# Window attention: another order of scores, transposes and outputs, and other PSUM banks for the outputs

## What was changed

On TensorE the scores of a unit are no longer issued all four first, in the order 2, 3, 0, 1, but two at a time in the order 0 to 3, each pair followed by two transposes of the unit three steps back. VectorE follows the same order: after two `swa_reduce` comes one `swa_keep`, and `swa_limits` stands behind all of them. The outputs `swa_o` move from the banks of scores 0 and 1 to the banks of transposed tiles 2 and 3. The banks of `b_out` follow. The low and high parts of block 1 are made one step later. In the second half of `b_out`, `tile_major` goes from 2 to 0.

```diff
--- before.py
+++ after.py
@@ -30,7 +30,6 @@
 SWA_JOBS = SWA_H // SWA_KV // 2
 SWA_PT, SWA_OUT = 3, 5
 SWA_BUFFERS = 3
-SWA_ORDER = (2, 3, 0, 1)
 MLA_H, NOPE, ROPE = 4, 128, 64
 Q_LAT, KV_LAT = 384, 256
 DIFF_H = 4
@@ -186,20 +185,25 @@
     for t in range(NT):
         jobs.put(near[t], "b_in", 3, t)
     for v in range(2, SWA_UNITS + SWA_PT - 1):
-        for i in SWA_ORDER if v < SWA_UNITS else ():
-            jobs.put(far[i], "swa_s", v, i)
-        for i in range(SWA_JOBS) if v >= SWA_PT else ():
-            jobs.put(near[i], "swa_pT", v - SWA_PT, i)
-        for half in range(2) if v >= SWA_OUT and v % 2 else ():
-            jobs.put(far[half], "swa_o", (v - SWA_OUT) // 2, half)
+        for i in range(SWA_JOBS):
+            if v < SWA_UNITS:
+                jobs.put(far[i], "swa_s", v, i)
+            if i % 2 and v >= SWA_PT:
+                for c in range(2):
+                    jobs.put(near[c], "swa_pT", v - SWA_PT, i - 1 + c)
+        if v >= SWA_OUT and v % 2:
+            for half in range(2):
+                jobs.put(near[2 + half], "swa_o", (v - SWA_OUT) // 2, half)
     for t in range(NT):
-        for i in range(SWA_JOBS) if t == 1 else ():
-            jobs.put(near[i], "swa_pT", SWA_UNITS - 1, i)
-        for half in range(2) if t == 2 else ():
-            jobs.put(near[half], "swa_o", NT - 1, half)
-        jobs.put(far[(t + 2) % NT], "b_out", 0, t)
+        if t == 1:
+            for i in range(SWA_JOBS):
+                jobs.put(near[i], "swa_pT", SWA_UNITS - 1, i)
+        if t == 2:
+            for half in range(2):
+                jobs.put(near[2 + half], "swa_o", NT - 1, half)
+        jobs.put(far[t], "b_out", 0, t)
     for t in range(NT):
-        jobs.put(near[(t + 2) % NT], "b_out", 1, t)
+        jobs.put(near[t], "b_out", 1, t)
     jobs.skip(NT)
     for k in range(KD):
         jobs.add("xT_c", k)
@@ -995,10 +999,12 @@
                     swa_scores(v, i)
             swa_input(3)
             for v in range(2, SWA_UNITS + SWA_PT - 1):
-                for i in SWA_ORDER[::2] if v < SWA_UNITS else ():
-                    swa_scores(v, i)
-                for i in range(SWA_JOBS) if v >= SWA_PT else ():
-                    swa_turned(v - SWA_PT, i)
+                for i in range(0, SWA_JOBS, 2):
+                    if v < SWA_UNITS:
+                        swa_scores(v, i)
+                    if v >= SWA_PT:
+                        swa_turned(v - SWA_PT, i)
+                        swa_turned(v - SWA_PT, i + 1)
                 if v >= SWA_OUT and v % 2:
                     swa_output((v - SWA_OUT) // 2)
 
@@ -1014,8 +1020,7 @@
 
             for half in range(2):
                 project([("b_out", half, t) for t in range(NT)], [("b_out", half, p) for p in range(4)],
-                        (o_hi["b_out"], o_lo["b_out"], 0), True, BANK, tile_major=4 if half == 0 else 2,
-                        ahead=last_tile if half == 0 else lambda t: None)
+                        (o_hi["b_out"], o_lo["b_out"], 0), True, BANK, tile_major=4 if half == 0 else 0, ahead=last_tile)
 
 
             stream_transposes("xT_c", c_xn, 2)
@@ -1560,17 +1565,18 @@
             for v in range(SWA_UNITS + SWA_PT + 1):
                 if v == 2:
                     swa_sum(1)
+                for i in range(SWA_JOBS):
+                    if v < SWA_UNITS:
+                        swa_reduce(v, i)
+                    if i % 2 and SWA_PT <= v < SWA_UNITS + SWA_PT:
+                        swa_keep(v - SWA_PT, i - 1)
                 if v < SWA_UNITS:
-                    for i in range(SWA_JOBS) if v < 2 else SWA_ORDER:
-                        swa_reduce(v, i)
                     swa_limits(v)
-                for i in range(0, SWA_JOBS, 2) if SWA_PT <= v < SWA_UNITS + SWA_PT else ():
-                    swa_keep(v - SWA_PT, i)
-                if v == SWA_UNITS:
-                    for half in range(4):
-                        swa_low(half // 2, half % 2)
                 if 1 <= v <= SWA_UNITS and v != 2:
                     swa_sum(v - 1)
+                if SWA_UNITS <= v <= SWA_UNITS + 1:
+                    for half in range(2):
+                        swa_low(v - SWA_UNITS, half)
                 if v >= SWA_OUT and v % 2:
                     q = (v - SWA_OUT) // 2
                     for half in range(2):
@@ -2297,8 +2303,8 @@
                     swa_exps(v)
                 if v == SWA_UNITS:
                     gated_high(0)
+                if v == SWA_UNITS + 1:
                     gated_high(1)
-                if v == SWA_UNITS + 1:
                     gated_high(2)
             gated_high(3)
             high_parts(split_at["c_in", 0, 0] + 2)
```

## The program it belongs to

```python
def swa_layer(x, g_norm, w_in, g_q, sinks, w_out, k_band, v_band, bias, mask):
    b, s, _ = x.shape
    nb = s // BLOCK                                   # 512 // 128 = 4
    proj = rmsnorm(x, g_norm) @ w_in                  # 1024 -> 2048
    q, gate = jnp.split(proj, [SWA_Q_WIDTH], axis=-1)
    q = rmsnorm(q.reshape(b, nb, BLOCK, SWA_KV_HEADS, SWA_GROUP, SWA_HEAD_DIM), g_q)
    scores = jnp.einsum('bnqkgd,bnjkd->bnkgqj', q, k_band).astype(jnp.float32)
    scores = scores * (SWA_HEAD_DIM ** -0.5) + bias[None, None]
    scores = jnp.where(mask[None, :, None, None], scores, -jnp.inf)
    sink = sinks.astype(jnp.float32).reshape(1, 1, SWA_KV_HEADS, SWA_GROUP, 1, 1)
    m = jnp.maximum(jnp.max(scores, axis=-1, keepdims=True), sink)
    p = jnp.exp(scores - m)
    p = p / (jnp.sum(p, axis=-1, keepdims=True) + jnp.exp(sink - m))
    o = jnp.einsum('bnkgqj,bnjkd->bnqkgd', p.astype(v_band.dtype), v_band)
    o = o.reshape(b, s, SWA_Q_WIDTH) * jax.nn.silu(gate)
    return x + o @ w_out
```

## The kernel as it stood

| what | value |
|---|---|
| time, median of 3 | 2047.55 us (2047.37 to 2049.25) |
| span of the profiled execution | 2045.8 us |
| TensorE matmul busy | 1963.6 us (96%) |
| VectorE busy | 1431.5 us (70%) |
| GpSimd busy | 911.9 us (45%) |
| ScalarE busy | 473.2 us (23%) |
| mean granted TensorE clock | 0.992 |

### Its profile

The page is one execution under the profiler, slowest core; times in us unless marked ns, Lnnn a source line. Parts: engine busy times, 40 slices in busy tenths (PEclk is TensorE's granted clock), DMA queues, the critical chain, the costliest instruction groups (busy, mean ns, idle before and its releaser), DMA issues.

```text
span 2045.8 us, 27110 instructions
## 1 busy us (share of the span) xinstructions
PE 1963.6 (96%) x9952; PEld 1439.2 (70%) x9952; DVE 1431.5 (70%) x3051; ACT 473.2 (23%) x998; POOL 911.9 (45%) x661
## 2 busy tenths in 40 slices
PE   7999999999989999999999999999999999998995
PEld 6888875878867875689886676666666666665663
DVE  3673125333273567639999999999999999987766
ACT  4123223233473326622221010100101010010100
POOL 4254432426543753423524455454545545453332
PEclk9999999999999999999999999999999999999998
DMA  9566422525201411124368999999999999999996
GB/s 253 153 219 206 148 93 93 173 74 175 83 12 46 129 41 52 42 90 155 127 239 355 421 421 422 422 421 422 415 421 416 416 416 416 412 421 421 415 422 228
DMA packets 92625, 527.05 MB, mean 258 GB/s; under 512 B 10048, under 2 KB 14576, under 8 KB 42992
## 3 DMA queue, kind: packets, MB, share of 16 engines
q1 hardware_dynamic: 49680, 246.95, 32.5%
q0 software_dynamic: 37440, 270.55, 32.4%
q10 hardware_dynamic: 5408, 8.34, 2.0%
HBM read 518.46 MB, written 7.34 MB: 257 GB/s over the span
## 4 chain that ended last, share of the span: by engine, by line
DMA 26%; DVE 21%; PE 15%; POOL 5%; issue 3%; ACT 1%; DVEq 0%; POOLq 0%; ACTq 0%
DMA ring<-in_peer_uv,consts 13%; DMA work<-in_peer_uv,consts 13%; PE ps L833 9%; DVE tables L2066 3%; DVE ring L2041 2%; DVE work L2041 2%; POOL ring L2636 2%; POOL work L2636 2%; DVE hT L2066 1%; DVE tmp L2091 1%; PE ps L1109 1%; PE ps L862 1%; DVE work L1824 1%; DVE work L1817 1%; DVE ring L2023 1%
## 5 line engine op out<-in xcount | busy, mean ns | idle before, releaser
L1242 PE MATMUL ps<-work,tmp 128*128 128x512 f32 x1008 | 450.7, 601 | 21.8 <-DVE tmp L2091 21.7
L1217 PE MATMUL ps<-hT,work 128*128 128x256 f32 x2048 | 466.0, 382 | 0.0
L1217 PEld LDWEIGHTS ps<-hT,work 128*128 128x128 f32 x2048 | 385.6, 190 | 75.5 <-issue 29.6
L2547 POOL TENSOR_TENSOR w_lo<-ring,w_hi 128x1024 fp32r<-128x1024 f32 (+2 forms) x116 | 274.2, 2370 | 337.0 <-ACT w_hi L2159 336.8
L1242 PEld LDWEIGHTS ps<-work,tmp 128*128 128x128 f32 x1008 | 191.4, 192 | 247.4 <-issue 215.5
L2636 POOL DMA_INDIRECT ring<-in_peer_uv,consts x128 | 234.8, 1834 | 256.7 <-DVE tables L2066 228.4
L2636 POOL DMA_INDIRECT work<-in_peer_uv,consts x128 | 228.3, 1784 | 264.5 <-DVE tables L2066 214.1
L2159 ACT ACTIVATE w_hi<-ring 128x1024 fp32r<-128x1024 f32 (+2 forms) x116 | 120.5, 1042 | 375.4 <-PE ps L833 267.0
L2041 DVE CUSTOM_DVE_ANT_0 ring<-ring,tables 128x1024 f32<-128x1024 f32 x128 | 155.5, 1223 | 50.0 <-DMA ring<-in_peer_uv,consts 48.4
L833 PE MATMUL ps<-w_hi,x_hi 128*128 128x512 f32 (+2 forms) x480 | 183.7, 383 | 1.8 <-DVE tmp L1589 1.1
L2041 DVE CUSTOM_DVE_ANT_0 work<-work,tables 128x1024 f32<-128x1024 f32 x128 | 155.4, 1223 | 39.2 <-DMA work<-in_peer_uv,consts 38.3
(11 more groups left out here) (353 smaller groups left out, 3103.1 us busy)
## 6 DMA issues: line engine op xcount, KB each, us to landing
work<-in_u_steps SPq DMA_DIRECT2D x64, 1024.0 KB, 9.0
work<-in_peer_v SPq DMA_DIRECT2D x64, 1024.0 KB, 9.0
ring<-in_a_w_in SPq DMA_DIRECT2D x48, 512.0 KB, 4.6
ring<-in_ada_w SPq DMA_DIRECT2D x48, 512.0 KB, 5.0
ring<-in_peer_w_q SPq DMA_DIRECT2D x32, 512.0 KB, 3.5
ring<-in_a_w_out SPq DMA_DIRECT2D x16, 512.0 KB, 4.1
ring<-in_b_w_in SPq DMA_DIRECT2D x16, 512.0 KB, 4.1
ring<-in_c_in SPq DMA_DIRECT2D x12, 512.0 KB, 4.0
```

Source lines behind the costliest of these rows:

```text
L1217: mm = pe.matmul(ps[:, 4 + s, j * DT:(j + 1) * DT], u_ring[:, s, j, k, :], hT[:, k, GATHERED * P:T], start=(k == 0), stop=(k == KD - 1))
L1242: mm = pe.matmul(ps[:, 2 * t + half, :], tmp[:, s, j * DT + t * P:j * DT + (t + 1) * P], v_ring[:, s, j, half * BANK:(half + 1) * BANK], s ...
L2547: pool.tensor_tensor(w_lo[q % NPIECE][:, 0:n], ring[:, at:at + n], w_hi[q % NPIECE][:, 0:n], ALU.subtract).then_inc(w_split, 1)
```

## On the chip

Slower: a run takes 0.82% more time than it did.

| | time, median | against before, 95% interval |
|---|---|---|
| before | 2048.65 us (6 runs) | |
| with the change | 2065.64 us (2064.87 to 2068.53, 6 runs) | 1.0082 (1.0070 to 1.0092) |

The change costs 17.0 us. The profiled execution spans 2064.0 us in place of 2045.8, and its mean granted TensorE clock is 0.987 in place of 0.992. Nine more executions of the changed kernel, the profiled one among them, took 2061.78 to 2066.82 us.

A forecast was written before the change was run, and what follows sets the result against it. TensorE was taken to set the time where the change acts. Later b_out start, 1.4 us, plus later norm and transposes, 1.7 us, made about 3 us (0.15%): 2050.5 us, range 2047.4 to 2053.5.

The forecast's parts named there:

- the outputs wait until the turned tiles of the same step are copied out: In the attention, `swa_o` in its new banks waits for a pair of copies, 1.28 us; it bites most at the end.
- a clock that falls again: In the last blocks, new bank waits hold TensorE until its clock falls: 2053 us; slower by over 0.2% had chance 0.28.
- copies that stand behind two low parts: Before b_out, block 2's `swa_o` waits for both unit 6 copies; b_out begins about 603.3 us, not 601.85: plus 1.4 us.
- The end of b_out: In b_out's second half, tiles end 1.4 us apart, not 2.7; third tile's norm and the transposes come later: plus 1.7 us.
- the scores' wait of 2.1 us for a gate: In the attention, unit 6's scores no longer wait for their bank; unit 7's exponentials come about 0.9 us earlier.

## Afterwards

### Why the prediction was wrong

The change was forecast to cost about 3 us (2050.5, range 2047.4 to 2053.5, from a kernel before of 2047.55) and cost 17.0 us (2065.64 us in place of 2048.65).

**The main cause was not in the sum at all.** The change gives the four turned tiles of a unit two PSUM banks in place of four. Tile 2 then waits until tile 0 has been copied out, and tile 3 until ScalarE has copied tile 1, which it does behind eight exponentials of 0.49 us. TensorE issues in order, so the next scores stand behind tile 3, VectorE's reductions behind the scores and ScalarE's next exponentials behind those: the wait returns to the engine that made it. With the change TensorE waited 12.9 us for such copies between 560 and 616 us, 4.65 of them in the last wait, whose length comes from the held low part told of below. With four banks again and everything else as changed, the kernel took 2057.72 us, 7.9 us less (6.6 by the ratios to the kernel before, 1.0050 against 1.0082). That is the largest single part, though not clear of the next one by its interval.

The step that failed was reading the bank plan. The prediction let the outputs wait until the turned tiles of the same step are copied out, which is so only if these tiles keep their four banks. In the changed kernel no output waits for a copy, as the outputs have two banks to themselves; the transposes wait, and for them the prediction had no term. In the run with four banks the outputs do wait, as forecast.

Part of the cost isn't waiting. TensorE's waits from 560 to 616 us grew by 7.9 us (13.7 in place of 5.8), and `b_out` begins 14.1 us later; the rest is the granted clock, 0.85 in the mean of this stretch in place of 0.97. The prediction named a clock that falls again as the way to clearly slower and put it at 2053 us, 12.6 us short of what came.

**The order of issue was not the cause.** With the order of before restored but two banks kept, the kernel took 2070.03 us, 4.4 us more than with the change. With two banks the paired order softens the damage, since the copy of tile 0 then comes in the middle of the reductions and not behind them. With four banks the old order was not run.

**Between the exponentials and b_out, a missed contention.** The prediction let the `swa_output` ahead of `b_out` wait for copies that stand behind two low parts, and priced the low parts at their usual length. But the change also puts the sum of unit 7 ahead of these low parts, and the sum starts GpSimd's 3.6 us division. The first of the two low parts began 0.50 us after the division, took 3.65 us in place of 0.69 and ended 0.55 us after the division did; copies, transposes and outputs waited behind it, and TensorE's granted clock had fallen to 0.50 by then. With only the sum put behind the low parts, the kernel took 2059.66 us, 6.0 us less, and the stretch from the last exponential to `b_out` 10.4 us in place of 14.8; before the change it is 6.4. The prediction was right that TensorE would wait here for copies behind two low parts (plus 1.4 us), but it is the transposes of the last two tiles that wait, and the size was far off: `b_out` came 14.1 us later in the trace, 8.5 of them in this stretch.

The Trainium skill, in SBUF — State Buffer, "SBUF: two separate sides", says that a VectorE instruction with two SBUF inputs and a GpSimd instruction that reads SBUF lock each other out for a whole instruction, as they share a port. The trace agrees: `swa_low` subtracts two SBUF tiles, GpSimd's division ran from 604.16 to 607.76 us, and the low part that began at 604.66 us ended at 608.31. That the division holds the low part is shown by the run that moved it. Before the change the four low parts of blocks 0 and 1 were made ahead of the sum, in 2.50 us together; only the first of block 2 fell into the end of the division, and took 1.29 us.

**The end of b_out: right in mechanism, about half in size.** Going piece by piece in all four pieces of the second half lets the token tiles end 1.4 us apart in place of 2.7, so the residuals and norms of the last tiles bunch behind the last matmul. This was priced at 1.7 us. By the trace it is 3.1 us: the first gather starts 450.6 us behind the start of `b_out` in place of 447.5, and with the last two pieces tile by tile again it is 447.5. The transposes of the next block start 52.5 us behind the start of `b_out` in place of 50.8, which is the 1.7 us of the forecast; the rest is that they took 4.09 us in place of 2.75, with a granted clock of 0.50 at their start where it was 1.00 before. That the estimate left out. The kernel took 2060.75 us with that part put back, 4.9 us less (3.3 by the ratios). What goes beyond 3.1 us lies ahead of `b_out` in the traces, in code that the two kernels share, and is within what executions of the same code differ by.

**The gain that was forecast is there, underneath.** The prediction took the scores' wait of 2.1 us for a gate to go, and it did. With four banks for the turned tiles and the paired order, the last exponential of unit 7 starts 33.8 us behind the scores of unit 2, against 34.8 before the change: 1.0 us less, where 0.9 had been forecast. Which share of this is the clock (1.00 there, down to 0.70 from 584 to 588 us before the change) and which the order or the banks of the outputs was not isolated.

**What the three parts leave.** With four banks, the low parts first and the last pieces tile by tile, the kernel took 2051.03 us, 1.0008 of before (0.9998 to 1.0018). These three parts therefore hold 14.6 us of the 17.0. `b_out` begins in that run at 603.8 us, where the prediction had 603.3, but this agreement is luck: in that trace all of the attention lies 1.6 us earlier, from the scores of unit 2 on. Counted from there, `b_out` begins 3.6 us later than before the change, where the prediction had about 1.4. The stretch from the last exponential to `b_out` takes 10.9 us in place of 6.4, where the prediction's figures give 8.8. The last 1.8 us are not told apart from nothing; whether they are the outputs' wait for copies in near banks 2 and 3 (2.25 us at the last output in that trace), with the slower matmuls behind it, the paired order, or the low and high parts of block 1 one step later, was not isolated.

### What to carry to other kernels

When a change renames buffers, write down for each buffer its users in order before pricing anything; fewer buffers between a producer that issues in order and a consumer that is busy with long batches can turn into a loop of waits, and here that alone was 7.9 of the 17.0 us. An instruction that is moved ahead of another can start a third engine's long operation: look at what the moved one releases, and at what that will collide with. And price the norm behind a projection by how far apart its tiles end, not by its last tile.

### What the hardware showed that was not expected

A VectorE instruction that GpSimd holds up doesn't show as waiting. In the list of waits the held low part has none for GpSimd; its line has a maximum of 3648 ns beside a median of 692, and in the chain the time stands as 2.92 us of "issue". A duration far above its group's median, at a time when GpSimd is busy, is the sign. The end of the hold is very regular. In every one of the seven traces one low part begins while the unit-7 division of 3.60 us runs, 0.44 to 2.87 us after its start, and ends 0.54 to 0.56 us after its end, so that it takes 3.70 us in the earliest case and 1.29 in the latest. An instruction that meets a long one late costs little; one that meets it at its start costs nearly all of it.

TensorE's granted clock fell to its half level in a stretch in which the engine was never idle for more than 2.1 us at a time: with the change it was 0.61 and 0.54 in the windows from 568 to 576 us, after waits of 0.81 and 2.09 us among short groups of matmuls. The Trainium skill, in TensorE: Matmul & The Clock Gate, "What's actually happening", says that the half rate is the default and activity releases it; the trace agrees with that as far as both levels go, 2.08 us for eight score matmuls at half clock and 1.14 at full. Such a wait costs more than its length: behind the held low part eight transposes took 1.97 us in place of 1.09 and the output 4.45 in place of 3.58. Where in the attention it falls differs between executions: another trace of the same code, with the same waits of 0.81 and 2.09 us, ran the eight scores behind them at full clock and fell to the half level some 5 us later.
